# Where the 1/8 of the softmax scale is applied in the second block's attention

**Profile.** The page is one execution under the profiler, slowest core; times in us unless marked ns, Lnnn a source line. Parts: engine busy times, 40 slices in busy tenths (PEclk is TensorE's granted clock), DMA queues, the critical chain, the costliest instruction groups (busy, mean ns, idle before and its releaser), DMA issues.

```text
span 2554.1 us, 34973 instructions
## 1 busy us (share of the span) xinstructions
PE 2348.1 (92%) x11902; PEld 1820.6 (71%) x11902; DVE 1624.9 (64%) x2716; ACT 1021.2 (40%) x1663; POOL 758.1 (30%) x470
## 2 busy tenths in 40 slices
PE   7988998988988889979999899999889998999997
PEld 5656666656667689975756678888667566788885
DVE  8765488765486667545566377666655664766665
ACT  4333543333544456543244243442233442444421
POOL 3201144201153256641101423334411014233343
PEclk9989999989998999989999999999989999999998
DMA  5401234401233245543210234446432102344463
GB/s 212 172 17 59 83 113 148 156 22 54 99 116 121 73 136 184 175 138 117 87 55 1 91 107 145 143 139 222 162 117 91 50 1 91 108 148 148 140 223 139
DMA packets 81120, 293.97 MB, mean 115 GB/s; under 512 B 9025, under 2 KB 10466, under 8 KB 79044
## 3 DMA queue, kind: packets, MB, share of 16 engines
q1 hardware_dynamic: 80964, 292.03, 33.3%
HBM read 289.90 MB, written 2.10 MB: 114 GB/s over the span
## 4 chain that ended last, share of the span: by engine, by line
PE 80%; DVE 10%; ACT 4%; issue 4%; POOL 1%; DMA 1%; ACTq 0%; SPq 0%; DVEq 0%; POOLq 0%
PE banks L1095 7%; PE banks L1089 7%; PE banks L1093 7%; PE banks L1118 4%; PE banks L1111 4%; PE banks L1112 4%; PE banks L826 3%; PE banks L827 3%; PE banks L831 3%; PE banks L986 2%; DVE banks L1591 2%; PE banks L538 2%; PE banks L1005 2%; PE banks L539 2%; PE banks L543 2%
## 5 line engine op out<-in xcount | busy, mean ns | idle before, releaser
L1390 ACT ACTIVATE wh_t<-ring 128x1024 fp32r<-128x1024 f32 x264 | 279.0, 1058 | 482.8 <-PE banks L1095 298.0
L1838 DVE TENSOR_TENSOR wl_t<-ring,wh_t 128x512 fp32r<-128x512 f32 x264 | 200.7, 761 | 280.4 <-ACT wh_t L1390 275.9
L2162 POOL TENSOR_TENSOR wl_t<-ring,wh_t 128x512 fp32r<-128x512 f32 x132 | 221.9, 1683 | 500.0 <-ACT wh_t L1390 500.0
L2204 POOL TENSOR_TENSOR wl_t<-ring,wh_t 128x512 fp32r<-128x512 f32 x132 | 236.5, 1792 | 397.2 <-ACT wh_t L1390 397.2
L2126 POOL TENSOR_TENSOR wl_t<-ring,wh_t 128x512 fp32r<-128x512 f32 x72 | 127.8, 1778 | 526.6 <-ACT wh_t L1175 526.5
L1089 PE MATMUL banks<-xh_t,wh_t 128*128 128x512 f32 (+1 forms) x960 | 203.0, 354 | 0.0
L1095 PE MATMUL banks<-xl_t,wh_t 128*128 128x512 f32 (+1 forms) x960 | 203.0, 354 | 0.0
L1093 PE MATMUL banks<-xh_t,wl_t 128*128 128x512 f32 (+1 forms) x960 | 203.0, 354 | 0.0
L1111 PE MATMUL banks<-gh_t,wh_t 128*128 128x512 f32 (+1 forms) x528 | 180.6, 354 | 1.0 <-ACT wh_t L1390 1.0
L1112 PE MATMUL banks<-gl_t,wh_t 128*128 128x512 f32 (+1 forms) x528 | 180.4, 354 | 0.0
L1089 PEld LDWEIGHTS banks<-xh_t,wh_t 128*128 128x128 f32 x960 | 161.4, 189 | 24.9
(11 more groups left out here) (371 smaller groups left out, 4761.5 us busy)
## 6 DMA issues: line engine op xcount, KB each, us to landing
ring<-w_d SPq DMA_DIRECT2D x338, 512.0 KB, 4.0
m_t<-wmod_d SPq DMA_DIRECT2D x160, 512.0 KB, 3.5
qh_t<-tables_d SPq DMA_DIRECT2D x6, 1024.0 KB, 4.8
m_t<-tables_d SPq DMA_DIRECT2D x6, 1024.0 KB, 7.5
par<-p_d SPq DMA_DIRECT2D x4, 696.0 KB, 5.7
x_t<-x_in_d SPq DMA_DIRECT2D x4, 512.0 KB, 6.4
big<-tables_d SPq DMA_DIRECT2D x2, 1024.0 KB
out_d<-x_t SPq DMA_DIRECT2D x4, 512.0 KB, 2.8
```

Of the source, the lines that this page charges most:

```text
L1390: nc.scalar.activation(WH[j % 2], slot2(j), ACT.Copy).then_inc(sm2["w2_hi"], 1)
L2162: pool.tensor_tensor(WL[j % 2][:, 0:512], slot2(j)[:, 0:512], WH[j % 2][:, 0:512].bitcast(F32), ALU.subtract).then_inc(sm2["w2_lo_a"], 1)
L2204: pool.tensor_tensor(WL[q % 2][:, 0:512], slot2(24 + q)[:, 0:512], WH[q % 2][:, 0:512].bitcast(F32), ALU.subtract).then_inc(sm2["w2_lo_a"], 1)
```

**Old kernel.**

- time, median of 3 runs: 2564.95 us (2556.0 to 2570.57)
- profiled execution, own time: 2556.0 us
- its span in the profile: 2554.1 us
- granted TensorE clock, mean of the span: 0.966 of full speed
- TensorE matmul busy: 2348.1 us (92%)
- VectorE busy: 1624.9 us (64%)
- ScalarE busy: 1021.2 us (40%)
- GpSimd busy: 758.1 us (30%)
- the chain that ended last: TensorE 80%, VectorE 10%, ScalarE 4%, issue 4%

**Computes.**

```python
def attend(q, k, v):
    s = jnp.einsum('bqhgd,bkhd->bhgqk', q, k).astype(jnp.float32) * (HEAD_DIM ** -0.5)
    p = jax.nn.softmax(s, axis=-1).astype(v.dtype)
    return jnp.einsum('bhgqk,bkhd->bqhgd', p, v)
...
q = rope2d(rmsnorm_2(px[..., Q0:K0].reshape(B, L, N_Q_HEADS, HEAD_DIM), g_q[i]), ang_r, ang_c)
...
attn_x = blocked_attention(q.reshape(B, L, N_KV_HEADS, GQA_GROUP, HEAD_DIM), k_all, v_all)
...
if not last:
    qc = rmsnorm_2(pc[..., Q0:K0].reshape(B, C, N_Q_HEADS, HEAD_DIM), g_q[i])
    attn_c = attend(qc.reshape(B, C, N_KV_HEADS, GQA_GROUP, HEAD_DIM), kc, vc).reshape(B, C, ATTN_W)
```

**Patch.** Before, the gain that multiplies the normalized queries was scaled by 0.125 once per layer. Now the gain stays as it is and the scores are 8 times larger: Exp multiplies its input by 0.125 itself, and its bias must be the row maximum times -0.125. The reduction therefore writes the plain maximum to another column, and a second operation of VectorE on 128x1 elements, which waits for the first through the Link, writes the bias. `LINK_DVE2` counts the Links of a pass.

```diff
-LINK_DVE2 = {True: 46, False: 64}
+LINK_DVE2 = {True: 61, False: 95}
...
                             nc.scalar.activation(v["PR"][half][:, 0:v["W"]], ps_t[:, 1536 + 1024 * half:1536 + 1024 * half + v["W"]], ACT.Exp,
-                                                 bias=st_t[:, 32 + i:33 + i], accum_out=st_t[:, 64 + i:65 + i]).then_inc(sm2["pe2"], 1)
+                                                 bias=st_t[:, 32 + i:33 + i], scale=0.125, accum_out=st_t[:, 64 + i:65 + i]).then_inc(sm2["pe2"], 1)
...
                 dve.wait_ge(*at2("loaded2", 16))
-                link(nc.vector.tensor_scalar(p2c(P_GQ), p2c(P_GQ), 0.125, None, ALU.mult))
                 dve.wait_ge(sm["mods_ready"], DEPTH * PER1["mods_ready"])
...
                     dve.wait_ge(*at2("sc2", i + 1))
                     o = 1536 + 1024 * (i % 2)
-                    nc.vector.tensor_reduce(st_t[:, 32 + i:33 + i], ps_t[:, o:o + v["W"]], AX_X, ALU.max, negate=True).then_inc(sm2["neg2"], 1)
+                    link(nc.vector.tensor_reduce(st_t[:, i:i + 1], ps_t[:, o:o + v["W"]], AX_X, ALU.max))
+                    nc.vector.tensor_scalar(st_t[:, 32 + i:33 + i], st_t[:, i:i + 1], -0.125, None, ALU.mult).then_inc(sm2["neg2"], 1)
```

**Estimate beforehand.** The prediction took the query attention's loop of maxima, Exps and next scores, about 4.5 us a pair, as the bound. Query 12.2 us plus context 2.2 us gave 14.4 us, or 0.56%: 2579 us, range 2571 to 2588.

**After the run.** The edit cost 0.6% of the run time.

The changed kernel took 2580.39 us (median of 6 executions, 2579.56 to 2584.67) against 2565.69 us for the kernel before in the same session (2556.0 to 2570.57). The ratio is 1.006 with a 95% interval of 1.004 to 1.0082: the change made the kernel slower by about 0.6%, 15 us.

The account below looks back on a forecast made before the run.

Parts of the forecast that it names:

- The size of the loop's loss: Query attention, 32 pairs: second Exp 2.26 instead of 1.88 us after the first maximum, 0.38 us a pair, 12.2 us.
- The linked pair in the trace of before: Reciprocal and the scaling that waits for it, used to size the added operation: 0.16 us, the next starting 0.20 us after.
- The context term: Context attention, 8 pairs: second Exp 1.20 instead of 0.92 us after the maxima, 0.28 us a pair, 2.2 us.
- That there was no slack: Query attention: TensorE's own work is as long as the 4.5 us loop, so nothing hides a longer loop.
- The rival that the second scaling hides behind the first Exp: Attention, 40 pairs: only about 0.2 us lost each, 8 us, 2573 us; no change had chance 0.36.
- The rival that VectorE, almost full, becomes the limit and the loop loses 0.5 us: Attention loop: VectorE's work grows 0.4 us a pair, a new wait brings time near 2586 us; no separate chance given.
- That removing the scaling of the gain saves nothing: Once per layer, far from the attention loop: one tiny scaling leaves VectorE, counted as nothing.

**Why the prediction was right, and what it left out.**

The prediction said 2579 us, slower by 0.56%; measured were 2580.39 us against 2565.69 us, a ratio of 1.006 with an interval of 1.004 to 1.0082.

- **The main cause.** Per tile the change puts a 0.15 us scaling, which has to wait for the row maximum, between that maximum and Exp, in a loop that had no slack: maxima, Exps, next scores. The second Exp starts 2.27 us after the first maximum instead of 1.88, a query pair takes 4.90 instead of 4.52 us, a context pair 2.52 instead of 2.27. With the added operation alone, the scale left where it was, the kernel took 2580.02 us and the pair the same 4.90 us. With TensorE at full clock (its first waits filled with a few extra matmuls) the three attention stages together took 193.13 us against 179.10 us in the kernel before, also at full clock: 14.0 us, of a measured 14.7 us for the whole kernel.
- **The size of the loop's loss was right.** Forecast were a second Exp 2.26 us after the first maximum and 0.38 us a pair in the queries; measured were 2.27 and 0.39. The linked pair in the trace of before that it was sized by (0.16 us, the next operation starting 0.20 us later) was close to the added one (0.15 us). The context term was slightly too large, 0.28 us a pair forecast and 0.25 measured, since each scaling took 0.15 instead of 0.16 us and the second maximum 0.41 instead of 0.42.
- **That there was no slack was right.** The reason given, for the queries, was that TensorE's own work of a pair is as long as the loop. It was: its groups of 1.56, 1.53 and 1.53 us followed one another without a listed wait, and TensorE now waits 0.42 us for Exp in front of each pair's scores. In the context pairs, where the reason does not hold, it already waited 0.39 us there and now waits 0.64: the chain of scores, maxima and Exps alone set that period. A further linked scaling added 0.38 us to a query pair again (5.29 us): nothing hides it.
- **The rival that the second scaling hides behind the first Exp fell.** The first Exp runs from 1.18 to 2.08 us after the first maximum, but the second scaling ends at 2.23, so the second Exp waits for VectorE, not for the first Exp.
- **The rival that VectorE, almost full, becomes the limit and the loop loses 0.5 us fell.** VectorE still idles in each pair of the last query layer: 0.28 us in front of the maxima, where the kernel before had about 0.20 us in front of the first reciprocal and none in front of the maxima. The same operation without any wait cost only 0.04 us a pair (4.56 us). With the wait the second maximum starts 1.09 us after the first, without it 0.94, with no such operation 0.87; then the second scaling stands in front of Exp. The slot is a tenth of the price; waiting and standing in the chain are the rest. The Trainium skill, in "VectorE: DVE Perf Modes", section "The DRAIN you can't avoid", holds that chaining operations without semaphores does not skip the emptying of the pipeline between them, measured on eight copies that took the same time either way. The trace here differs for an operation on 128x1 elements: it starts 0.08 us before the maximum ends without a wait and 0.03 us behind its end with one, and the wait moves the second maximum by 0.15 us (1.09 against 0.94); the measurement decides.
- **The term left out is TensorE's clock.** The sum took it as full. In the changed kernel's profile it fell to 1.2 GHz (granted clock 0.50) behind the first query pair's wait of 3.34 us, where eight score matmuls took 2.93 instead of 1.56 us, and the three stages lost 4.6 us to it; with short fills of matmuls in these waits the clock stayed full and the loss was gone from the stages. The kernel before lost nothing to it in one profile and 3.5 us in another, so what the change adds by it is the difference of two varying losses, 4.6 or 1.1 us by these profiles. The whole time did not show it: with the waits filled the kernel took 2579.82 us. That the longer waits make the fall more frequent is suggested (nine stages of nine with the linked scaling, four of nine without) but not shown. The Trainium skill, in "TensorE: Matmul & The Clock Gate", section "Part 1: The HAM clock gate (the "warmup" mystery)", says that an idle TensorE is held at 1.2 GHz until it has been busy, and that the number of slow matmuls varies from run to run. The traces here agree with both: 2.93 us behind the wait and 1.56 us at the next pair's scores, and 0 and 3.5 us lost by one kernel.
- **That the number came out within 1.4 us is in part luck.** Six executions of the kernel before spread from 2556.0 to 2570.57 us, and the interval of the ratio allows a loss of 10 to 21 us. The mechanism is shown by the periods, not by how close the total came.
- **That removing the scaling of the gain saves nothing** was not measured by itself. With it kept and the rest of the added work in place the time was the same (2580.02 against 2580.39 us), so within a spread of some microseconds there is nothing to see.

What stays open: with the added operation but no wait for it, the kernel took 2570.28 us, a ratio of 1.0024 (1.0007 to 1.0042), though its longer period accounts for 1.3 us only. In its profile, 5.3 of the 18.7 us above the first profile of the kernel before lie in the attention stages and 8.4 us ahead of them, where nothing was edited; a second profile of the unchanged kernel was as long (2572.0 against 2572.8 us). The ten executions had a mean granted clock of 0.960, the 23 of the kernel before in the same session one of 0.962. An excess of this size thus occurs without any edit, but whether the operation has a part in it, no run here shows.

**What to carry to other kernels.**

In a loop that hands work between engines, find the operation whose end releases the next engine. An operation put in front of that release costs its full length and its wait for its input (here 0.39 us a pair for two operations of 0.15 us, and 0.38 us for two more), while the same operation beside the chain cost 0.04 us. A sign, a negation or a scale that a reduction or an activation can do in the same instruction should not become an instruction of its own there. Here its price could be read ahead from a pair of linked operations of that engine in the trace.

**What the runs showed of the hardware.**

- Whether TensorE falls to half clock behind the same wait differs between executions of one kernel. Behind the first query layer's wait of 2.95 us, the kernel before ran its eight score matmuls in 1.56 us (granted clock 1.00, 2.4 GHz) in one profile and in 2.93 us (granted clock 0.50, 1.2 GHz) in another; its three attention stages lost 0 and 3.5 us.
- An operation on 128x1 elements that does not wait starts on VectorE 0.08 us before the reduction ahead of it ends, and the next reduction 0.06 us after it. With a Link it starts 0.03 us after the reduction's end (2031.84 after 2030.85 + 0.96).
- Two executions of one kernel differed by 17.9 us (2554.1 and 2572.0 us) with the same 11902 matmuls: TensorE was busy 2348.1 and 2364.5 us, at mean granted clocks of 0.966 and 0.959.
